# Head norms by rows: root and reciprocal once per token and head, spread back to the columns by TensorE

### What is the reference?

```python
    kk = heads(k * k_k.astype(f32))
    kk = kk * lax.rsqrt(jnp.maximum(jnp.sum(kk * kk, -1, keepdims=True), 1e-24))
    k = k * (1.0 + (a - 1.0) * k_a.astype(f32))
    rh, kh, vh, ah = heads(r), heads(k), heads(v), heads(a)
    y = wkv7_scan(rh, heads(decay), kh, vh, -kk, kk * ah)
    mean = jnp.mean(y, -1, keepdims=True)
    var = jnp.mean(jnp.square(y - mean), -1, keepdims=True)
    y = ((y - mean) * lax.rsqrt(var + RWKV_GN_EPS)).reshape(Bsz, L, D_RWKV)
    y = y * ln_w.astype(f32) + ln_b.astype(f32)
    bonus = jnp.sum(rh * kh * r_k.astype(f32), -1, keepdims=True) * vh
    return (y + bonus.reshape(Bsz, L, D_RWKV)) * g
```

### What was edited?

The squares are now the stationary operand and two columns of `head_sum` the moving one, so that the totals stand with tokens on the partitions and 2 x 8 (token tile, head) columns: 128x16. VectorE's reading of them, ScalarE's root and VectorE's reciprocal work on that tile. TensorE then multiplies each column, broadcast to 64 stationary columns, with the identity, which puts the value of each token on the 64 partitions of its head; VectorE multiplies the key or the result with these banks directly. In the input part the root is waited for, and the reciprocal taken, ahead of a STEP and not behind it, and the spread stands on TensorE one unit of the input projection after the last low-rank products. The bonus and the mean still use `head_sums_tensor`.

```diff
--- before.py
+++ after.py
@@ -2161,6 +2161,7 @@
     s.AR = mem.new("rw_AR", 4, TT, 2 * P)
     s.b, s.k, s.bend, s.kend = (mem.new(f"rw_{name}", 4, SEQ) for name in ("b", "k", "bend", "kend"))
     s.bk_at = mem.at - 16 * SEQ
+    s.heads = mem.new("rw_heads", 2 * HEADS)
     s.chunk_decay, s.v_cols = mem.new("rw_chunk_decay", 4, N_CHUNK), mem.new("rw_v_cols", 4, SEQ)
     inner = mem.part()
     scan_memory(s, mem)
@@ -2175,6 +2176,32 @@
 flat4 = lambda v: v.rearrange("p k s -> p (k s)")
 
 
+def head_totals_tensor(c, pe, banks, src, *key):
+
+    yield from pe.wait_ge(*key, "squares")
+    bank = yield from banks.take(pe, *key, "totals")
+    for t in range(TT):
+        for k in range(4):
+            n = HEADS * t + 2 * k
+            ins = pe.e.matmul(bank[:, n:n + 2], src[:, k, t * P:(t + 1) * P], c.head_sum[:, 0:P:64], start=True, stop=True)
+    ins.then_inc(*pe.mark(*key, "totals"))
+
+
+def head_spread_tensor(c, pe, banks, rows, *key):
+
+    yield from pe.wait_ge(*key, "inverse")
+    for k0 in range(0, 4, 2):
+        bank = yield from banks.take(pe, *key, "spread", k0)
+        for k in range(k0, k0 + 2):
+            for t in range(TT):
+                at = (k - k0) * SEQ + t * P
+                for e in range(2):
+                    n = HEADS * t + 2 * k + e
+                    ins = pe.e.matmul(bank[64 * e:64 * e + 64, at:at + P], rows[:, n:n + 1].to_broadcast([P, 64]), c.identity,
+                                      start=True, stop=True)
+        ins.then_inc(*pe.mark(*key, "spread", k0))
+
+
 def head_sums_tensor(c, pe, banks, src, *key):
     yield from pe.wait_ge(*key, "squares")
     for k in range(0, 4, 2):
@@ -2213,10 +2240,11 @@
     yield from lora_tensor(c, s, 1)
     yield STEP
     yield from lora_tensor(c, s, 2)
-    yield from head_sums_tensor(c, pe, banks, s.rw_work, "rw kk")
+    yield from head_totals_tensor(c, pe, banks, s.rw_work, "rw kk")
     yield STEP
     yield from lora_tensor(c, s, 3)
     yield STEP
+    yield from head_spread_tensor(c, pe, banks, s.heads, "rw kk")
     yield STEP
     yield from head_sums_tensor(c, pe, banks, s.rw_work, "rw bonus")
     for _ in range(5):
@@ -2237,7 +2265,7 @@
         yield STEP
     yield from lora_scalar(c, s, 3)
     yield from act.wait_ge("rw kk", "sums")
-    act.e.activation(s.ka, s.ka, ACT.Sqrt).then_inc(*act.mark("rw kk", "root"))
+    act.e.activation(s.heads, s.heads, ACT.Sqrt).then_inc(*act.mark("rw kk", "root"))
     yield STEP
     yield STEP
     for name, src, scale in (("before", s.rw_work, 1.0), ("until", s.run, 1.0), ("inverse", s.run, -1.0)):
@@ -2262,10 +2290,9 @@
     dve.wait_own()
     dve.e.tensor_tensor(s.rw_work, s.kk, s.kk, MULT).then_inc(*dve.mark("rw kk", "squares"))
     yield STEP
-    for k in range(0, 4, 2):
-        yield from dve.wait_ge("rw kk", k)
-        dve.e.tensor_scalar(s.ka[:, k:k + 2, :], as_cols(banks.of("rw kk", k)), 1e-24, None, MAX).then_inc(
-            *dve.mark("read", "rw kk", k))
+    yield from dve.wait_ge("rw kk", "totals")
+    dve.e.tensor_scalar(s.heads, banks.of("rw kk", "totals")[:, 0:2 * HEADS], 1e-24, None, MAX).then_inc(
+        *dve.mark("read", "rw kk", "totals"))
     dve.also("rw kk", "sums")
     yield STEP
     yield from dve.wait_ge("read", "rw", "icl", 3)
@@ -2273,12 +2300,13 @@
     yield from dve.wait_ge("chunk starts")
     dve.wait_own()
     dve.e.tensor_tensor_scan(flat4(s.run), s.chunk_start, flat4(s.logw), 0.0, MULT, ADD).then_inc(*dve.mark("rw run"))
-    yield STEP
     yield from dve.wait_ge("rw kk", "root")
-    dve.e.reciprocal(s.ka, s.ka).then_inc(*dve.mark())
-    dve.wait_own()
-    dve.e.tensor_tensor(s.kk, s.kk, s.ka, MULT).then_inc(*dve.mark())
-    dve.wait_own()
+    dve.e.reciprocal(s.heads, s.heads).then_inc(*dve.mark("rw kk", "inverse"))
+    yield STEP
+    for k in range(0, 4, 2):
+        yield from dve.wait_ge("rw kk", "spread", k)
+        dve.e.tensor_tensor(s.kk[:, k:k + 2, :], s.kk[:, k:k + 2, :], as_cols(banks.of("rw kk", "spread", k)), MULT).then_inc(
+            *dve.mark("read", "rw kk", "spread", k))
     for k in range(4):
         ins = dve.e.tensor_scalar(s.ka[:, k, :], s.icl[:, k, :], -1.0, col("rwkv_k_a_2", k), ADD, MULT)
     ins.then_inc(*dve.mark())
@@ -2618,8 +2646,9 @@
     pe, banks = c.rw.pe, c.rw_banks
     yield from head_sums_tensor(c, pe, banks, s.rw_yT, "rw mean")
     yield STEP
-    yield from head_sums_tensor(c, pe, banks, flat_work(s), "rw var")
-    yield STEP
+    yield from head_totals_tensor(c, pe, banks, flat_work(s), "rw var")
+    yield STEP
+    yield from head_spread_tensor(c, pe, banks, s.heads, "rw var")
     yield STEP
     yield from add_branch_tensor(c, s, pe, banks, 0, s.rw_yT)
 
@@ -2629,11 +2658,11 @@
 
 
 def rwkv_output_scalar(c, s):
-    act, work = c.rw.act, flat_work(s)
+    act = c.rw.act
     yield STEP
     yield STEP
     yield from act.wait_ge("rw var", "sums")
-    act.e.activation(work, work, ACT.Sqrt).then_inc(*act.mark("rw var", "root"))
+    act.e.activation(s.heads, s.heads, ACT.Sqrt).then_inc(*act.mark("rw var", "root"))
     yield STEP
 
 
@@ -2649,16 +2678,17 @@
     yield STEP
     dve.wait_own()
     dve.e.tensor_tensor(work, yT, yT, MULT).then_inc(*dve.mark("rw var", "squares"))
+    yield from dve.wait_ge("rw var", "totals")
+    dve.e.tensor_scalar(s.heads, banks.of("rw var", "totals")[:, 0:2 * HEADS], 1.0 / 64, 64e-5, MULT, ADD).then_inc(
+        *dve.mark("read", "rw var", "totals"))
+    dve.also("rw var", "sums")
+    yield from dve.wait_ge("rw var", "root")
+    dve.e.reciprocal(s.heads, s.heads).then_inc(*dve.mark("rw var", "inverse"))
+    yield STEP
     for k in range(0, 4, 2):
-        yield from dve.wait_ge("rw var", k)
-        dve.e.tensor_scalar(work[:, k:k + 2, :], as_cols(banks.of("rw var", k)), 1.0 / 64, 64e-5, MULT, ADD).then_inc(
-            *dve.mark("read", "rw var", k))
-    dve.also("rw var", "sums")
-    yield STEP
-    yield from dve.wait_ge("rw var", "root")
-    dve.e.reciprocal(work, work).then_inc(*dve.mark())
-    dve.wait_own()
-    dve.e.tensor_tensor(yT, yT, work, MULT).then_inc(*dve.mark())
+        yield from dve.wait_ge("rw var", "spread", k)
+        dve.e.tensor_tensor(yT[:, k:k + 2, :], yT[:, k:k + 2, :], as_cols(banks.of("rw var", "spread", k)), MULT).then_inc(
+            *dve.mark("read", "rw var", "spread", k))
     dve.wait_own()
     for k in range(4):
         ins = dve.e.tensor_scalar(yT[:, k, :], yT[:, k, :], col("rwkv_ln_w_2", k), col("rwkv_ln_b_2", k), MULT, ADD)
```

More of the change, by code:

```diff
@@ L2275, in rwkv_input_vector @@
     dve.e.tensor_tensor_scan(flat4(s.run), s.chunk_start, flat4(s.logw), 0.0, MULT, ADD).then_inc(*dve.mark("rw run"))
+    yield from dve.wait_ge("rw kk", "root")
+    dve.e.reciprocal(s.heads, s.heads).then_inc(*dve.mark("rw kk", "inverse"))
     yield STEP
-    yield from dve.wait_ge("rw kk", "root")
-    dve.e.reciprocal(s.ka, s.ka).then_inc(*dve.mark())
-    dve.wait_own()
-    dve.e.tensor_tensor(s.kk, s.kk, s.ka, MULT).then_inc(*dve.mark())
-    dve.wait_own()
+    for k in range(0, 4, 2):
+        yield from dve.wait_ge("rw kk", "spread", k)
+        dve.e.tensor_tensor(s.kk[:, k:k + 2, :], s.kk[:, k:k + 2, :], as_cols(banks.of("rw kk", "spread", k)), MULT).then_inc(
+            *dve.mark("read", "rw kk", "spread", k))
     for k in range(4):
```

### What does the profiler show before the change?

The page is one execution under the profiler, slowest core; times in us unless marked ns, Lnnn a source line. Parts: engine busy times, 40 slices in busy tenths (PEclk is TensorE's granted clock), DMA queues, the critical chain, the costliest instruction groups (busy, mean ns, idle before and its releaser), DMA issues. The chain is left out here.

```text
span 1794.8 us, 21644 instructions
## 1 busy us (share of the span) xinstructions
PE 1541.8 (86%) x8851; PEld 1288.1 (72%) x8851; DVE 1007.2 (56%) x1254; ACT 779.9 (43%) x1137; POOL 226.7 (13%) x337
## 2 busy tenths in 40 slices
PE   2979779997978879998979897788959589999996
PEld 1968669996877769997878786457848466666664
DVE  6557456666564344445473515984153666666665
ACT  3455255445454344444442222323100276666662
POOL 5421100001132000001880001220001000000000
PEclk9897789999887889999999997679969599999998
DMA  9745158776571046554433231001312369999882
GB/s 341 257 180 179 58 187 294 265 256 210 155 263 38 1 165 197 188 189 131 153 110 104 69 106 48 1 0 45 105 41 74 144 234 349 344 339 348 341 313 94
DMA packets 134585, 310.32 MB, mean 173 GB/s; under 512 B 6239, under 2 KB 99766, under 8 KB 114902
## 3 DMA queue, kind: packets, MB, share of 16 engines
q1 hardware_dynamic: 130326, 299.18, 47.1%
q0 software_dynamic: 3584, 8.71, 1.9%
q10 hardware_dynamic: 576, 1.05, 0.2%
HBM read 307.87 MB, written 1.05 MB: 172 GB/s over the span
## 5 line engine op out<-in xcount | busy, mean ns | idle before, releaser
L310 DVE TENSOR_TENSOR mlp_weights_lo<-weights,mlp_weights_hi 128x2048 fp32r<-128x2048 f32 x64 | 146.5, 2291 | 68.4 <-ACT mlp_weights_hi L300 67.5
L251 PE MATMUL bank<-mlp_in_hi,mlp_weights_hi 128*128 128x256 f32 x512 | 147.3, 288 | 10.3 <-DVE mlp_in_lo L694 10.3
L3501 DVE TENSOR_TENSOR expert_pair_lo<-weights,expert_pair_hi 128x2048 fp32r<-128x2048 f32 x53 | 119.9, 2290 | 63.9 <-ACT expert_pair_hi L3492 63.9
L252 PE MATMUL bank<-mlp_in_lo,mlp_weights_hi 128*128 128x256 f32 x512 | 147.0, 287 | 0.0
L253 PE MATMUL bank<-mlp_in_hi,mlp_weights_lo 128*128 128x256 f32 x512 | 147.0, 287 | 0.0
L300 ACT ACTIVATE mlp_weights_hi<-weights 128x2048 fp32r<-128x2048 f32 x64 | 121.9, 1908 | 55.9 <-issue 46.6
L251 PE MATMUL bank<-expert_pair_hi,x_block_hi 128*128 128x512 f32 x280 | 113.9, 407 | 5.2 <-issue 5.2
L253 PE MATMUL bank<-expert_pair_hi,x_block_lo 128*128 128x512 f32 x280 | 110.2, 394 | 0.0
L252 PE MATMUL bank<-expert_pair_lo,x_block_hi 128*128 128x512 f32 x280 | 110.2, 394 | 0.0
L251 PEld LDWEIGHTS bank<-mlp_in_hi,mlp_weights_hi 128*128 128x128 f32 x512 | 100.5, 196 | 12.1 <-issue 11.1
L562 DVE SCALAR_TENSOR_TENSOR ada<-weights,cond,ada 128x2048 f32<-128x2048 f32 x42 | 100.0, 2380 | 2.3 <-DMA weights<-in_w_ada 1.6
(11 more groups left out here) (738 smaller groups left out, 3858.7 us busy)
## 6 DMA issues: line engine op xcount, KB each, us to landing
weights<-in_w_ada SPq DMA_DIRECT2D x48, 1024.0 KB, 5.0
weights<-in_w_in SPq DMA_DIRECT2D x45, 1024.0 KB, 5.1
weights<-in_expert_w_gate SPq DMA_DIRECT2D x35, 1024.0 KB, 4.8
weights<-in_w_up SPq DMA_DIRECT2D x32, 1024.0 KB, 5.5
weights<-in_w_down SPq DMA_DIRECT2D x32, 1024.0 KB, 5.1
weights<-in_expert_w_up SPq DMA_DIRECT2D x18, 1024.0 KB, 6.1
weights<-in_expert_w_down SPq DMA_DIRECT2D x18, 1024.0 KB, 6.7
expert_raw<-in_expert_w_up SPq DMA_DIRECT2D x17, 1024.0 KB, 6.0
```

What stands on the lines that cost most here:

```text
L251: pe.e.matmul(out, lhsT[0], rhs[0], start=start, stop=False)
L252: pe.e.matmul(out, lhsT[0], rhs[1], start=False, stop=False)
L310: dve.e.tensor_tensor(lo, ring.view(name), hi.bitcast(F32), SUB).then_inc(*dve.mark(*self.key, "low", n))
L3501: dve.e.tensor_tensor(pair[1][:, :, part], expert_raw(s, kind, n), pair[0][:, :, part].bitcast(F32), SUB).then_inc(*dve.mark("expert", "lo ...
```

### How long did it take before?

| what | value |
|---|---|
| time, median of 3 runs | 1790.57 us (1790.54 to 1796.24) |
| the profiled execution's own time | 1796.08 us |
| its span in the profile | 1794.8 us |
| TensorE matmul busy | 1541.8 us (86%) |
| TensorE weight load busy | 1288.1 us (72%) |
| VectorE busy | 1007.2 us (56%) |
| ScalarE busy | 779.9 us (43%) |
| GpSimd busy | 226.7 us (13%) |
| mean granted TensorE clock | 0.9 |

### Faster or slower?

New time over old: 0.9964, so close to no change.

| | before | after |
|---|---|---|
| median | 1790.64 us (9 runs, 1790.46 to 1796.24) | 1786.39 us (9 runs, 1780.89 to 1789.06) |
| ratio after/before | | 0.9964, 95% interval 0.9950 to 0.9978 |
| span of the profiled execution | 1794.8 us | 1787.5 us |
| VectorE busy | 1007.2 us | 993.6 us |
| mean granted TensorE clock | 0.900 | 0.904 |

The kernel is faster: the ratio over all runs gives 0.36%, the two medians alone are 4.3 us (0.24%) apart, and the two profiled executions 7.3 us.

The account below looks back on a forecast made before the run. The prediction saw two limits: a serial chain at the output norm (-2.1 us, plus -0.5 us from a better clock) and VectorE's unbroken work at the key's norm (-4.5 us). Sum -7.1 us: 1783.5 us, between 1778.5 and 1788.5 us.

Parts of the forecast that it names:

- The result norm as a serial chain: Output norm after the scan: nothing else left to do, so variance sums to last product shrink from 12.6 to 10.5 us.
- Totals: Result norm: 16 small TensorE passes for the totals, at 0.12 to 0.25 us each, about 3.0 us.
- the small steps between: Result norm: read, root and reciprocal of 16 columns, about 1.05 us with hand-overs.
- A better clock for the up product behind it: Behind the result norm: TensorE rests less, so the branch's product may begin at a better clock, 0.5 us gained.
- The key norm on VectorE's path: Key norm: VectorE runs without pause while TensorE waits; without the 6.54 us reciprocal, bonus products come about 4 us sooner.
- That this carries through to the end: Input projection: following units hang on VectorE's order, so the key norm's gain was expected to reach the end, -4.5 us.
- The way to the other side: Both norms: lower clock at the output costs 1.9 us, input spread of 4.4 us cancels the gain there: 1792.5 us.

### Why was the prediction right in direction and size, and which of its steps were wrong?

The prediction was 1783.5 us (1778.5 to 1788.5), 7.1 us less than 1790.57 us. Measured were 1786.39 us, in the range and 2.9 us above its middle, beside 1790.64 us for the kernel before. Compared stage by stage in the traces, the change is worth 7.2 us. That this is the predicted sum is partly luck: both gains were sized too small, and a loss of 2.6 us between them was not foreseen.

**The main cause.** The kernel became faster because VectorE's reciprocal, which over 128x1024 elements took 6.5 us at each of two places where VectorE sets the end of the stage, takes 0.23 and 0.26 us over 128x16 elements. With the key's reciprocal put back into the changed kernel, the key norm's stage went from 52.7 us back to 58.0 us (58.7 us before the change). The whole kernel went back to the time of the kernel before (ratio 0.9998, interval 0.9984 to 1.0013), though the result norm's gain was still in it; the other 4.0 us are a later stage that ran longer at the lower clock, see below. At the result norm nothing was put back, but its chain has no branches: the reciprocal is 6.3 us shorter, the other steps 2.1 us together, and the spread costs 3.7 us, which makes the 4.6 us. The key norm changed alone gave a ratio of 0.9984 (0.9970 to 0.9997), the result norm alone 0.9983 (0.9969 to 0.9996); by stages 3.4 and 3.8 us, which add up to 7.2 us. The Trainium skill, VectorE: DVE Perf Modes, "First, the fixed hardware budget", says that the reciprocal runs as an iterated divide with a repeat count of 8. This case's trace agrees that it costs more than a single pass over the data: 6.5 us beside 1.2 us for a product over the same 128x1024 elements.

**The result norm as a serial chain: right, its gain undersized.** The prediction had 10.5 us in place of 12.6 us from the variance sums to the last product with the norm; measured were 8.0 us. The wrong term is the spread: it was counted as 64 passes in 5.5 us, at a clock between the two levels, but 8 heads by 2 token tiles at two passes each are 32. These took 3.7 us, and all of them ran at the lower clock (0.50 from 1330.71 to 1334.42 us); at the key norm the same 32 passes took 1.97 us at full clock. So the count was twice too high and the clock was taken too well, and the two errors cancel in part. Totals (2.8 us for 3.0), the small steps between (0.8 us for 1.05) and the last product (0.7 us for 0.95) came out a little shorter too. The gain was 4.6 us, not 2.1 us.

**A better clock for the up product behind it: wrong.** The prediction gave 0.5 us for TensorE's shorter rest. The rest ahead of the up product shrank from 13.7 us to 4.7 us, and yet the product took 17.1 us for 16.4 us, 0.6 us more. The clock stood at 1.00 from 1335.0 to 1338.3 us, while TensorE rested, and had fallen to 0.50 when the product began at 1339.12 us; 6.0 us of the product ran at the lower clock where it had been 4.8 us.

**The key norm on VectorE's path: right, its gain undersized.** The prediction let the bonus products come 4 us sooner; they came 6.4 us sooner (906.7 us for 913.1 us), since the spread on TensorE took 2.0 us, not 4.4 us, with half the passes that were counted, and held VectorE up by 0.8 us only. The stage as a whole became 6.0 us shorter, where 4.5 us were predicted.

**That this carries through to the end: wrong, and this is the costliest step.** Of the 6.0 us 3.4 us arrive. The three stages from 999.1 to 1114.8 us in the kernel before take 3.0, 1.6 and 0.8 us longer, and a fourth, to 1218.0 us, gives 2.7 us back. Each of these differences goes with the time at the lower clock: 10.2 us for 3.4 us where the 3.0 us are lost, 3.4 us for none where the 1.6 us are lost, 18.1 us for 15.3 us where the 0.8 us are, 46.8 us for 59.8 us where the 2.7 us come back. Three runs speak for the clock as the cause and not a companion, the last of them directly. With two more products on VectorE the key norm came 3.1 us later, and this delay was gone some 115 us later: the wait ahead of the slowed matmuls was 2.15 us as without it, and their 24 passes took 2.3 us for 3.3 us. With the key's long reciprocal put back the first of these stages was slower still, 27.2 us with 11.9 us at the lower clock, which ate most of the result norm's gain. And with TensorE given matmuls to do during its waits of 2.1 to 3.0 us for the attention maps, the clock stayed at 1.00 from 985 to 1045 us and the two stages took 43.7 us for 49.9 us.

The Trainium skill, TensorE: Matmul & The Clock Gate, "HAM oscillation — how this bites in real kernels", describes a tensor engine that waits between bursts, falls back to half its clock and starts each burst cold. Here the trace of the changed kernel agrees in part: behind a rest of 2.1 us the clock fell to half, and 24 passes took 3.3 us that take 1.8 us at full clock, but it fell 1.2 us into the burst, whose first eight passes still took 1.09 us as in the kernel before. The kernel before has the same rest of 2.15 us, and its 24 passes took 1.8 us; so behind rests of one length the clock fell in one kernel and not in the other.

**The way to the other side** was that TensorE stays at the lower clock through totals and spread at the result norm, 1.9 us more than before, and that the spread eats the gain at the key norm. (By the prediction's own rates, 4.0, 1.05, 8.8 and 0.95 us, the first would be 2.2 us more.) The first of the two came in the main: the clock was 0.50 from 1328.1 to 1334.9 us, which takes in the last 1.8 us of the totals and all of the spread. It still was no loss, since the spread has 32 passes: at the lower clock they took 3.7 us, not the 8.8 us that 64 were priced at. The second didn't come: the spread cost VectorE 0.8 us of waiting.

**Why the medians say 4.3 us and not 7.2 us.** The executions of one kernel differ by 4.1 to 8.7 us. The traces of eight executions (two of the changed kernel, one of each other) show the key norm's stage beginning between 877.1 and 882.3 us of the span, all behind identical code. In the two traces of the changed kernel the stages from there repeat within 0.05 us, and so do the stages up to the result norm in the kernel before and in the one with the result norm alone changed, though these begin 2.9 us apart. In the first comparison six of nine executions of the kernel before lay at 1790.6 us; in the next two, with 30 and 11 executions, its median was 1793.8 and 1793.7 us. The changed kernel, run again, had 1786.58 us for 1793.66 us, 7.1 us less; the measured ratio is 0.9964 (0.9950 to 0.9978) both times. The interval, 3.9 to 9.0 us, holds the 7.2 us of the stages.

**What stays open.** Why the clock falls in one arrangement and not in another with the same rests: with the long reciprocal put back the program stood within 0.8 us of its place in the kernel before and still ran 11.9 us of the stage that follows at the lower clock where that had 3.4 us. No run separated what tips it.

### What carries over to other kernels?

When a quantity is one scalar per row and group, take root and reciprocal on it before it is spread; where VectorE's path is full or the chain is serial, an instruction of 6.5 us for one of 0.25 us is worth the 32 small passes that spread it (2.0 us at full clock, 3.7 us at the lower one). Count passes by multiplying out the loops, since the spread was counted with twice its passes here, the largest error of a term within either norm's part. A gain made ahead of a stretch in which TensorE rests and works by turns is no sure gain at the end: compare stages with their time at the lower clock, and expect a few microseconds to go or come there.

### What was unexpected of the hardware?

- A delay of 3.1 us on VectorE cost nothing: the stage of 23 to 26 us that followed ran 3.0 us faster with 6.8 us less at the lower clock, and from there the stages of the two kernels agreed within 0.2 us.
- Added work made the kernel faster: eight more matmuls of 128x512 in TensorE's waits shortened the stages by 3.4 us in sum in the trace. The medians differ by 2.1 us, which is likely but not clear of noise.
- In both traces of the changed kernel the lower clock comes at the same places of the program from the key norm's stage on, even though they lie 4.9 us earlier in the span of one: the stages repeated within 0.05 us. Earlier than 200 us of the span it did not, and there the two executions part.
- The reciprocal costs 5.3 times a product over the same elements (6.54 and 1.23 us for 128x1024), but 0.23 us for 128x16, where reading the totals from their bank over the same tile takes 0.18 us.
- Sixteen passes with 128 stationary columns and only two moving ones took 2.77 us at the result norm, two thirds of it at the lower clock, and 1.84 us at the key norm at full clock, 0.12 us each. TensorE's weight load was busy in 2.67 of the 2.77 us, so the time lies with the stationary side and not with the two columns.
